# A two-layer hybrid trunk step: latent attention items in another order with keys in raw places, and matrix products ahead of transposes at two hand-overs

### What does this kernel compute?

```python
def run_layer(l, x, cond, shared, mix_p, ffn_p, ctx):
    m = jax.nn.silu(cond) @ ada_w + ada_b
    sh1, sc1, g1, sh2, sc2, g2 = jnp.split(m[:, None, :], 6, axis=-1)
    h = rms_norm(x, n1_g) * (1.0 + sc1) + sh1
...
def mixer_even(h, p, ctx):
    z = h @ w_in                       # u (convolution input), q, k, v
    u, q, k, v = jnp.split(z, EVEN_SPLITS, axis=-1)
    conv = conformer_conv(u, dw_w, dw_b, ln_g, ln_b)
...
def mla_keys(ckv, kr, w_kvb, k_g, rope):
    kv = (ckv @ w_kvb).reshape(B, S, MLA_HEADS, MLA_NOPE + MLA_V)
    k_nope, v = jnp.split(kv, [MLA_NOPE], axis=-1)
    k = jnp.concatenate([k_nope, jnp.broadcast_to(kr[:, :, None, :], (B, S, MLA_HEADS, MLA_ROPE))], axis=-1)
    k = rms_norm(k, k_g)
    if rope is not None:
        k = jnp.concatenate([k[..., :MLA_NOPE], apply_rope(k[..., MLA_NOPE:], rope[0], rope[1])], axis=-1)
    return k, v
...
def mixer_odd(h, p, ctx):              # differential attention || latent attention
    q = rms_norm((rms_norm(qa, qa_g) @ w_qb).reshape(B, S, MLA_HEADS, MLA_QK), mq_g)
...
    om = attend(q[:, :, :, None], k_m, v_m)[:, :, :, 0]
    o = jnp.concatenate([od.reshape(B, S, DIFF_W), om.reshape(B, S, MLA_HEADS * MLA_V)], axis=-1)
    return o @ w_out, state
```

### Which lines change?

In the front, the four first steps of `conv_products` no longer stand ahead of the last modulation block's product; all eight come behind it, and the last spread and the last two transposes come behind the first of them. Behind the differential attention, the first latent unit's products come ahead of the transposes of that attention's last output tile. The seven items go in the order 1, 2, 4, 5, 0, 3, 6 and are transposed in the order 1, 2, 4, 0, 3, 5, 6; keys stand in two raw slots of the ring, and the load into the first of those slots waits until the last transpose of the items is copied out. The first items are begun some groups earlier. In the latent attention one output unit is split at head 12 and one at head 18, where two were split at head 8.

```diff
--- before.py
+++ after.py
@@ -54,7 +54,7 @@
 PREP_ASIDES = 2
 LATE_FROM = 6
 LAT_SPLIT = 23
-LAST_SPLIT = 8
+LAST_SPLITS = {12: 0, 18: 1}
 OUT_SPLIT = 23
 AHEAD = S - 1
 
@@ -664,6 +664,19 @@
             return pv_done, sum(NS - NS // ATT[b]["per"] for b in range(a)) + s - s // per + 1
 
 
+
+
+        ITEMS2 = [1, 2, 4, 5, 0, 3, 6]
+        TURNS2 = [1, 2, 4, 0, 3, 5, 6]
+
+        def latent_tile(m):
+
+            if m < NT:
+                return qm[:, m, :]
+            i = m - NT
+            at = place["unit", base["out", 1] + 1 + i // 2] * SLOT + i % 2 * MLA_H * QK
+            return raw[:, at:at + MLA_H * QK]
+
         def heads_of(prep, m):
             if prep == 0:
                 z, heads, hd, sq = zq[:, m, 0:640], 10, HD, work[:, (1242, 2528)[m % 2]:(1242, 2528)[m % 2] + 640]
@@ -671,8 +684,8 @@
                 z, heads, hd = zd[:, m % NT, m // NT * DIFF_W:(m // NT + 1) * DIFF_W], 8, HD
                 sq = work[:, 1248 + m % 2 * DIFF_W:1248 + (m % 2 + 1) * DIFF_W]
             else:
-                z, heads, hd = qm[:, m % NT, :], MLA_H, QK
-                sq = scr[:, 256:1024] if m % 2 == 0 else hf[:, :, :].rearrange("p a b -> p (a b)")
+                z, heads, hd = latent_tile(m), MLA_H, QK
+                sq = scr[:, 256:1024] if ITEMS2.index(m) % 2 == 0 else hf[:, :, :].rearrange("p a b -> p (a b)")
             z, sq = (v.rearrange("p (h d) -> p h d", h=heads) for v in (z, sq))
             return z, heads, hd, sq
 
@@ -686,7 +699,7 @@
         def item_ready(m):
             if m in ROTATED:
                 return turned_in, ROTATED.index(m) + 1
-            return z_ready, Z2 + 1 + sum(n not in ROTATED for n in range(m))
+            return z_ready, Z2 + 1 + sum(n not in ROTATED for n in ITEMS2[:ITEMS2.index(m)])
 
         def lat_columns(g):
 
@@ -788,6 +801,8 @@
                         kind, m = order[n - RING]
                         sp.wait_ge(aside_used if kind == "block" else lo_ready, m + 1)
                     kind, m = order[n]
+                    if order[n] == ("unit", base["out", 1] + 1):
+                        sp.wait_ge(psT_free, first["attend2"]["T"])
                     if kind == "block":
                         load_block(m)
                     else:
@@ -1145,8 +1160,8 @@
                         split_to(ou)
                     if a == 1 and s == LAT_SPLIT:
                         split_to(base["lat", 1] + 1)
-                    if a == 2 and s == LAST_SPLIT:
-                        split_to(base["out", 1] + 1)
+                    if a == 2 and s in LAST_SPLITS:
+                        split_to(base["out", 1] + LAST_SPLITS[s])
                     if a == 1 and s % 4 == 1 and s > 4:
                         square_root(stats[:, 12:14], stats[:, 10:12], 1.0 / P, eps_rms)
                         table_of(ACT.Exp)
@@ -1207,6 +1222,8 @@
             front_features(3)
             split_to(1)
             norms[0] += 1
+            key_copies = [0]
+
             def squares(prep, m):
 
                 z, _, _, sq = heads_of(prep, m)
@@ -1216,7 +1233,8 @@
                     act.copy(z[:, :, 0:NOPE], kv[:, t, :].rearrange("p (h d) -> p h d", h=MLA_H)[:, :, 0:NOPE]
                              ).then_inc(keys_part, 1)
                     act.copy(z[:, :, NOPE:QK], kr.unsqueeze(1).to_broadcast([P, MLA_H, ROPE])).then_inc(keys_part, 1)
-                    act.wait_ge(keys_part, 2 * t + 2)
+                    key_copies[0] += 2
+                    act.wait_ge(keys_part, key_copies[0])
                 act.activation(sq, z, ACT.Square).then_inc(squares_made, 1)
 
             def transposed_in(g, dst):
@@ -1313,22 +1331,29 @@
                     act.wait_ge(psB_full, b + 1)
                     dst = lat_columns(g)
                     act.copy(dst, psB[b % 3][:, 0:dst.shape[-1]]).then_inc(lat_out, 1)
-                if g in (7, 11):
+                if g in (5, 7):
                     act.wait_ge(psB_free, first["lat"]["B"] + 2 * NT)
-                    squares(2, g // 11)
-                if g == 13:
-                    qk_root(QK, MLA_H)
+                    squares(2, ITEMS2[g // 7])
+                if g in (9, 11):
+                    qk_root(QK, MLA_H, MLA_H * (g // 11))
             g0 = first["prep2"]["T"]
             act.wait_ge(psB_free, first["lat"]["B"] + 14)
-            for m in range(NT + 4):
-                if m + 1 < NT + 4:
-                    qk_root(QK, MLA_H, MLA_H * ((m + 1) % 2))
-                if m + 2 < NT + 4:
-                    squares(2, m + 2)
+            def turned_heads(p):
+                m = TURNS2[p]
                 t = m if m < NT else m - NT
                 for half in range(2):
-                    transposed_in(g0 + 2 * m + half,
+                    transposed_in(g0 + 2 * p + half,
                                   (qT2 if m < NT else kT2)[0:QK, 4 * half:4 * half + 4, t * P:(t + 1) * P])
+
+            for p in range(NT + 4):
+                if 0 < p < NT + 3:
+                    qk_root(QK, MLA_H, MLA_H * ((p + 1) % 2))
+                if p + 2 < NT + 4:
+                    squares(2, ITEMS2[p + 2])
+                if p >= 2:
+                    turned_heads(p - 2)
+            turned_heads(NT + 2)
+            turned_heads(NT + 3)
             attend(2)
             for j in range(YC):
                 step(base["out", 1] + j)
@@ -1592,7 +1617,8 @@
                         aside(a, s)
                     if i in (otile_at(0), otile_at(1)):
                         o_transpose(a, i // 8 - 1)
-                o_transpose(a, NT - 1)
+                if a != 1:
+                    o_transpose(a, NT - 1)
 
             def o_transpose(a, t):
                 g = otgroup(a, t)
@@ -1721,10 +1747,6 @@
                             last.then_inc(full_sem, 1)
 
             for d in range(FRONT):
-                if d == FRONT - 1:
-                    for k in range(4):
-                        pe.wait_ge(hT_lo, H["norm0"] + k + 1)
-                        conv_products(k)
                 aside_product(d)
                 if d == 1:
                     pe.wait_ge(const_in, 16 * 12)
@@ -1733,13 +1755,16 @@
                                  ident[0:CW * CT, 0:CW * CT]).then_inc(psT_full, 1)
                 if d > 0:
                     front_spread(d - 1)
-                if d >= 4:
+                if 4 <= d < FRONT - 1:
                     turn(0, 0, 2 * d - 8)
                     turn(0, 0, 2 * d - 7)
-            front_spread(FRONT - 1)
-            for k in range(4, KD):
+            for k in range(KD):
                 pe.wait_ge(hT_lo, H["norm0"] + k + 1)
                 conv_products(k)
+                if k == 0:
+                    front_spread(FRONT - 1)
+                    turn(0, 0, KD - 2)
+                    turn(0, 0, KD - 1)
             norms[0] += 1
             for j in range(1, CT):
                 for q in range(QKV0) if j == AHEAD_CONV else ():
@@ -1826,18 +1851,21 @@
             attend(1)
             pe.wait_ge(spread_free, LATE_0 + LATE)
             pe.wait_ge(hT_lo, H["latT"] + 3)
+            pe.wait_ge(psB_free, first["lat"]["B"])
             for j in range(2):
                 unit_b(base["lat", 1] + j, first["lat"]["B"] + NT * j, (hTh[:, 4:6, :], hTl[:, 4:6, :]))
+                if j == 0:
+                    o_transpose(1, NT - 1)
             ck = [ckvT(h).rearrange("p (a b) -> p a b", a=1) for h in (hTh, hTl)]
             for j in range(2):
                 unit_b(base["lat", 1] + 2 + j, first["lat"]["B"] + 2 * NT + 4 * j, ck, 4)
             g0 = first["prep2"]["T"]
             for n in range(14):
-                pe.wait_ge(*item_ready(n // 2))
+                pe.wait_ge(*item_ready(TURNS2[n // 2]))
                 free_t(g0 + n)
                 for j in range(4):
                     h = n % 2 * 4 + j
-                    src = qm[:, n // 2 % NT, h * QK:(h + 1) * QK]
+                    src = latent_tile(TURNS2[n // 2])[:, h * QK:(h + 1) * QK]
                     last = pe.transpose(psT[(g0 + n) % 2][0:QK, j * P:(j + 1) * P], src, ident)
                 last.then_inc(psT_full, 1)
             pe.wait_ge(psT_free, g0 + 14)
@@ -2072,7 +2100,7 @@
             def sums_item(prep, m, at=0):
 
                 _, heads, _, sq = heads_of(prep, m)
-                dve.wait_ge(squares_made, PREP_AT[prep] + m + 1)
+                dve.wait_ge(squares_made, PREP_AT[prep] + (ITEMS2.index(m) if prep == 2 else m) + 1)
                 dve.tensor_reduce(stats[:, SS + at:SS + at + heads], sq, AX.X, ALU.add).then_inc(ms_ready, 1)
                 asked[0] += 1
                 return asked[0]
@@ -2184,8 +2212,8 @@
                         split_to(ou)
                     if a == 1 and i == LAT_SPLIT + 1:
                         split_to(base["lat", 1] + 1)
-                    if a == 2 and i == LAST_SPLIT + 1:
-                        split_to(base["out", 1] + 1)
+                    if a == 2 and i - 1 in LAST_SPLITS:
```

(41 more changed lines are left out.)

### What does the profiler show before the change?

How to read it: one execution, slowest core, us unless ns; L and a number is a source line. 1 busy time by engine, 2 the same in 40 slices (tenths; PEclk the granted TensorE clock), 3 DMA queues, 4 the chain that set the end, 5 groups by cost and what they waited for, 6 DMA issues and landing times.

```text
span 1422.5 us, 19778 instructions
## 1 busy us (share of the span) xinstructions
PE 1279.1 (90%) x7731; PEld 1125.1 (79%) x7731; DVE 901.8 (63%) x1165; ACT 772.7 (54%) x1118; POOL 282.1 (20%) x236
## 2 busy tenths in 40 slices
PE   5896899899999998987966898999999999999895
PEld 3794567799899987974655698889989889889794
DVE  1448756543443335665664624889789799799776
ACT  3467664532233326224545324677777777777673
POOL 0368850100110012000003011012302303213113
PEclk9997899999999998986985896999999999999998
DMA  9842994152533344412930121599899899899882
GB/s 310 238 129 97 300 322 137 38 163 97 170 119 106 120 145 134 148 47 95 302 115 0 32 82 47 175 342 326 275 343 315 279 340 329 277 340 320 284 284 86
DMA packets 178361, 277.68 MB, mean 195 GB/s; under 512 B 7120, under 2 KB 105192, under 8 KB 178264
## 3 DMA queue, kind: packets, MB, share of 16 engines
q1 hardware_dynamic: 176040, 269.87, 57.3%
q0 software_dynamic: 2224, 6.49, 1.6%
HBM read 274.02 MB, written 2.31 MB: 194 GB/s over the span
## 4 chain that ended last, share of the span: by engine, by line
PE 71%; DVE 12%; issue 8%; ACT 4%; POOL 2%; DMA 2%; SPq 1%; DVEq 0%; ACTq 0%; POOLq 0%
PE psB L1938 5%; PE psB L1940 5%; PE psB L1939 5%; PE psB L1448 4%; PE psB L1449 4%; PE psB L1450 4%; PE psA L1938 3%; PE psA L1940 3%; PE psA L1939 3%; DVE Wl L2550 2%; PE psB L1534 2%; PE psB L1678 2%; PE psB L1676 2%; PE psB L1677 2%; PE psA L1889 2%
## 5 line engine op out<-in xcount | busy, mean ns | idle before, releaser
L2550 DVE TENSOR_TENSOR Wl<-raw,Wh 128x1408 fp32r<-128x1408 f32 (+2 forms) x144 | 247.2, 1740 | 58.0 <-ACT Wh L1348 57.3
L2001 DVE TENSOR_TENSOR Wl<-raw,Wh 128x2048 fp32r<-128x2048 f32 (+4 forms) x64 | 133.7, 2096 | 142.2 <-ACT Wh L1000 141.8
L1348 ACT CAST Wh<-raw 128x1408 fp32r<-128x1408 f32 (+2 forms) x144 | 196.9, 1375 | 27.6 <-PE psA L1940 14.4
L1000 ACT CAST Wh<-raw 128x2048 fp32r<-128x2048 f32 (+4 forms) x64 | 109.8, 1724 | 117.0 <-PE psB L1678 64.2
L1938 PE MATMUL psA<-Wh,hTh 128*128 128x352 f32 x360 | 118.2, 328 | 0.7 <-ACT hTl L1354 0.7
L1940 PE MATMUL psA<-Wh,hTl 128*128 128x352 f32 x360 | 116.6, 324 | 0.0
L1939 PE MATMUL psA<-Wl,hTh 128*128 128x352 f32 x360 | 116.0, 322 | 0.0
L1448 PE MATMUL psB<-Wh,hTh 128*128 128x256 f32 (+2 forms) x356 | 105.5, 296 | 6.7 <-DVE Wl L2001 2.2
L905 POOL TENSOR_TENSOR yc<-yc,work 128x414 f32<-128x414 f32 x90 | 100.9, 1143 | 53.0 <-ACT work L1099 50.4
L1449 PE MATMUL psB<-Wl,hTh 128*128 128x256 f32 (+2 forms) x356 | 104.8, 294 | 0.0
L1450 PE MATMUL psB<-Wh,hTl 128*128 128x256 f32 (+2 forms) x356 | 104.7, 294 | 0.0
(11 more groups left out here) (366 smaller groups left out, 3399.2 us busy)
## 6 DMA issues: line engine op xcount, KB each, us to landing
raw<-in_l_moe_w SPq DMA_DIRECT2D x108, 704.0 KB, 5.6
raw<-in_l_ada_w SPq DMA_DIRECT2D x48, 1024.0 KB, 6.0
raw<-in_l_ffn_w SPq DMA_DIRECT2D x28, 1024.0 KB, 5.3
raw<-in_l_moe_w SPq DMA_DIRECT2D x27, 768.0 KB, 6.1
gate_b<-in_l_moe_w SPq DMA_DIRECT2D x18, 768.0 KB, 7.0
gate_b<-in_l_moe_w SPq DMA_DIRECT2D x18, 704.0 KB, 5.9
raw_tail<-in_l_moe_w SPq DMA_DIRECT2D x18, 704.0 KB, 5.8
raw<-in_l_w_in SPq DMA_DIRECT2D x11, 1024.0 KB, 5.3
```

What stands on the lines that cost most here:

```text
L1000: act.copy(hi_of(u), raw_of(u)).then_inc(hi_ready, 1)
L1348: act.copy(half_of(Wh, h), raw_half(h)).then_inc(half_hi, 1)
L2001: dve.tensor_tensor(lo_of(u), raw_of(u), hi_of(u).bitcast(F32), ALU.subtract).then_inc(lo_ready, 1)
L2550: dve.tensor_tensor(half_of(Wl, h), raw_half(h), half_of(Wh, h).bitcast(F32), ALU.subtract).then_inc(half_lo, 1)
```

### How fast was the old version?

| what | value |
|---|---|
| median of 3 runs | 1424.7 us (1424.59 to 1427.39) |
| the profiled execution's own time | 1424.29 us |
| its span in the trace | 1422.5 us |
| TensorE busy | 1279.1 us, 90% of the span |
| VectorE, ScalarE, GpSimd busy | 63%, 54%, 20% |
| mean DMA | 195 GB/s |
| chain that ended last | TensorE 71%, VectorE 12%, issue 8%, ScalarE 4%, GpSimd 2%, DMA 2% |

### What did the forecast say?

Each place has its own limit: weights loading at the front, a relay with little overlap in the latent items, TensorE's low clock in the latent attention. 0.5 + 7 + 2 = 9.5 us gives 1415.2 us, range 1408.5 to 1421.5.

### Did it help?

Run time stayed within half a per cent, down by 0.29%.

| | before | changed |
|---|---|---|
| median | 1424.7 us (9 runs, 1421.96 to 1428.13) | 1419.37 us (9 runs, 1418.45 to 1424.39) |
| span of the profiled execution | 1422.5 us | 1416.9 us |
| ratio changed to before | | 0.9971, 95% interval 0.9957 to 0.9985 |

The changed kernel is 0.29% faster, 4.1 us by the ratio (2.1 to 6.1 us), and 5.6 us by the two profiled spans.

The account below looks back on a forecast made before the run.

Parts of the forecast that it names:

- The latent items: Latent items stage, a relay with little overlap: first rotation near 739.7 us, end near 762 us, 7 us less.
- The splits: Latent attention: two back-to-back splits hold TensorE up at low clock until about 798 us; apart and later, 2 us less.
- the forecast's own way to the other side: Latent attention: split stalls send TensorE from full clock to half, sixteen heads at 3.2 for 1.65 us; 12 us back, about 1428 us.
- The front: Front: last modulation block some 6 us earlier, but the next stage waits for input projection weights; 0.5 us gain.
- The products ahead of the last transposes: Latent products moved ahead of a transpose: three PSUM banks are emptied only behind that tile's split; gain about nothing.

### Why the forecast had the sign right and the size wrong

The forecast was 1415.2 us, 9.5 us faster. The changed kernel took 1419.37 us against 1424.7, and by the ratio it is 4.1 us faster. One of its three terms had the wrong sign.

- **Main cause.** The change holds a gain and a loss. The new order of the latent items, with keys in places of their own and together with the products ahead of the last transposes, put alone into the kernel before, made it 7.3 us faster (4.7 to 9.8). The later splits (heads 12 and 18 of the latent attention for head 8), put alone into it, made it 3.3 us slower (1.6 to 5.0). With the front, which alone gave a ratio of 1.0007 (0.9992 to 1.0022), the three add up to about 3 us faster (-7.3 + 3.3 + 1.0), within the 2.1 to 6.1 us of the whole.
- **The latent items: the total right, in part by luck.** The forecast took 7 us for this stage, and it is 7.1 us shorter (65.12 to 58.00 us; 58.0 to 59.6 us in the five traces with the new order, 65.1 us in the three with the old). The mechanism is as it said: keys need no longer wait for a query's place, and the first rotation begins at 738.11 us, near the 739.7 us expected, after a stretch that was 2.2 us shorter. Inside it two sizes were off and made up for each other. Four rotations of 3.8 us were to end near 756 us (from 739.7 us that sum gives 754.9): they took 18.2 us from the first to the last, to 756.33 us. About eight halves of transposes of 0.95 us were to follow and end near 762 us (that sum gives 763.6 without the root): only four came behind the last rotation, at full clock and some 0.56 us each, and the attention's table load stands at 760.18 us.
- **The splits: the step that failed.** "Apart and later, they should cost less: 2 us." They cost more. The sum counted pauses, and not how long the clock stays at half after one. In the kernel before, the splits of head 8 stop TensorE just after its clock has risen (granted 0.91 and 0.94 in 782 to 786 us, which the forecast read as low clock throughout), and it is at half for 10 us more. In the changed kernel one pause of 1.97 us at head 12, where ScalarE's 1.9 us cast of the weights held up the copy of a finished output tile, is followed by 23.5 us at a granted 0.51, each head at 3.20 us for 1.65. The attention went from 51.9 to 57.3 us. With the splits back at head 8 in the changed kernel it took 52.0 us; with no split in it, the clock stayed at full up to the wait ahead of the output projection, and the kernel took 1411.9 us, 0.9931 of before. Between its first fall in that attention and its last rise the clock stood at half for some 20 us in all in the kernel before, 34 us in the changed one, 24 us with the splits back at head 8 and 10 us with none (windows of 0.5 us). The cost of the later splits was measured against head 8 at three places: 3.3 us in the kernel before, 6.4 us beside the new items with the old front (0.9949 against 0.9994), and 0.9 us beside the whole change (0.9965 against 0.9971), where the intervals overlap. So the forecast's own way to the other side was the right mechanism. Its size wasn't: sixteen heads at 3.2 us for 1.65 are 24.8 us, and not the 12 us it gave; about seven heads ran so, and part of that had been lost at head 8 already, so that some 5 us were lost in the trace.
- **The front: no gain that these runs can tell.** It was said that weights on their way bound the next stage, 0.5 us. The load was issued 3.7 us earlier and landed at 69.36 instead of 69.29 us, with the DMA engines busy for 0.96 and 0.92 of the stretches around. By time the front was compared three times: alone it was 1.0 us slower; taken out of the changed kernel it left it 3.3 us slower (0.9994 against 0.9971); and beside the new items with the splits at head 8 the kernel was 2.3 us slower with it (0.9965 against 0.9949). The signs differ, so 0.5 us is neither confirmed nor refuted.
- **The products ahead of the last transposes: no gain in the trace.** They were taken for nothing, as the PSUM banks are emptied only behind that tile's split. From the copy of the middle tile, the first latent product came after 15.4 us instead of 18.8, but TensorE then waited 2.96 us for VectorE, and the last one began after 33.6 us (735.78 - 702.18) instead of 32.5 (736.89 - 704.38). No run has them alone.
- **What stays open.** Why the clock stays at half for some 23.5 us after the pause at head 12, where it rises 10 us after it fell at head 8, isn't explained by these runs. With the splits back at head 8 in the changed kernel it didn't rise before the pause at all (half from some 767 to 790.5 us), and the attention took the same 52 us. Nor do the runs show whether the head or the splitting one at a time matters. And the effects don't add up to the microsecond: runs of one kernel differ by 3 to 11 us, and in the eight profiles the middle tile of the differential attention is copied anywhere from 701.3 to 708.0 us, ahead of most of the change. So the changed kernel with its splits back at head 8 (0.9965) can't be told from the changed kernel (0.9971) by time, though its attention is 5.3 us shorter in the trace.

### What carries over to other kernels?

Before work on a helping engine is put into a TensorE stage, read the granted clock window by window, before and after: the same kind of pause was followed by 10 us at half clock at one head and by 23.5 us at another, and that, more than its own 2 us, set its price. Moving such work by a few heads is therefore to be tried and not argued; here the best of three places was none within the stage. The pause arose where a weight cast on ScalarE came just ahead of a hand-over that needs ScalarE itself; with the cast away, the same hand-over left a gap of 0.41 us. When a change has independent parts, time each alone: here a part that gained 7 us hid one that lost 3 us.

### What did the runs show of the hardware?

TensorE was busy almost without a gap and the clock still stayed low: in the changed kernel the window 783.0 to 806.5 us has TensorE busy for 23.31 of 23.50 us at a granted 0.51, in small products and transposes. The Trainium skill, "TensorE: Matmul & The Clock Gate", section "What's actually happening", names two states of the clock, 1.2 and 2.4 GHz. The windows agree, with 0.50 or 1.00 wherever no change of level falls inside.

The same GpSimd operation takes 0.72 or up to 1.40 us. In the changed kernel the one of 1.40 us at 748.44 us starts while VectorE scales an item from two operands in SBUF; the one of 0.72 us at 749.91 us runs beside a sum on VectorE, which reads one:

```profile
748.29 0.96 DVE L2125 SCALAR_TENSOR_TENSOR work<-work,stats 128x768 f32<-128x768 f32 x1
748.44 1.40 POOL L969 TENSOR_TENSOR raw<-raw,cst 128x256 f32<-128x256 f32 x1
749.81 0.95 DVE L2104 TENSOR_REDUCE stats<-hf 128x8 f32<-128x768 f32 x1 [0.56 <-ACT hf L1238]
749.91 0.72 POOL L970 TENSOR_TENSOR raw<-raw,scr 128x256 f32<-128x256 f32 x1
```

From 748.44 to the end of VectorE's operation at 749.25 us are 0.81 us, and the surplus of 0.68 us is no longer than this overlap. The Trainium skill, "SBUF — State Buffer", section "Who interferes with whom", says that a VectorE instruction with two SBUF inputs contends with a GpSimd one that reads SBUF; these rows agree. In the four rotations (738.11 to 756.33 us) all eight operations that took longer than their shortest time overlap such an instruction. Together the operations took 15.6 us, where they would take 10.9 us at the shortest times seen (0.46 and 0.72 us), so 4.7 of the 18.2 us are put down to it.
